# Access order of the gated state-space product in a hybrid encoder block

## The diff under test

The product walks its two inputs in the order in which they lie, i outside and n inside, and its output, which lies in token order, with a step of eight elements. Before, the output was walked in its order and the inputs with a step. Values, types, buffers and waits are the same.

```diff
@@ -1083,9 +1083,8 @@
             w = min(64, NO - 64 * t)
             for co in range(4):
                 v.wait_ge(act_done, act_at("sig", t, co))
-                tt(ys2[:, co, 512 * t:512 * t + 8 * w].rearrange("p (n i) -> p n i", i=8),
-                   sig[co][:, 0:8 * w].rearrange("p (i n) -> p n i", i=8),
-                   ysJ[:, co, :, 64 * t:64 * t + w].rearrange("p i n -> p n i"), MUL, "ys2", t, co)
+                tt(ys2[:, co, 512 * t:512 * t + 8 * w].rearrange("p (n i) -> p i n", i=8),
+                   sig[co][:, 0:8 * w].rearrange("p (i n) -> p i n", i=8), ysJ[:, co, :, 64 * t:64 * t + w], MUL, "ys2", t, co)
 
         def squares_summed(t):
```

## The program it belongs to

```python
ys = s5_bidirectional(u, ...)                       # (b, l, 512), float32
ys = jax.nn.gelu(ys, approximate=False)
ys = ys * jax.nn.sigmoid(ys @ w_glu[i].astype(F32)) # the product that is changed
mixed = jnp.concatenate([rms_norm(attn, norm_attn_g[i]), rms_norm(ys, norm_ssm_g[i])], axis=-1)
x = x + (mixed.astype(x.dtype) @ w_out[i]).astype(x.dtype)
```

## Where the time went without the edit

| | before |
|---|---|
| median of 3 runs | 1038.41 us (1036.56 to 1051.78) |
| the profiled execution's own time | 1037.94 us |
| its span, slowest core | 1036.4 us (cores 1027.2 to 1036.4) |
| TensorE busy | 820.8 us, 79% |
| VectorE busy | 765.3 us, 74% |
| ScalarE busy | 548.7 us, 53% |
| GpSimd busy | 208.0 us, 20% |
| gating stage | about 377 to 406 us of the span |
| chain that ended last | PE 62%, DVE 14%, issue 9%, ACT 8% |

### Profiler output for the unedited kernel

How to read it: one execution, slowest core, us unless ns; L and a number is a source line. 1 busy time by engine, 2 the same in 40 slices (tenths; PEclk the granted TensorE clock), 3 DMA queues, 4 the chain that set the end, 5 groups by cost and what they waited for, 6 DMA issues and landing times.

```text
span 1036.4 us, 18328 instructions; the slowest of 8 cores (1027.2 to 1036.4 us)
## 1 busy us (share of the span) xinstructions
PE 820.8 (79%) x5850; PEld 451.3 (44%) x5894; DVE 765.3 (74%) x1292; ACT 548.7 (53%) x970; POOL 208.0 (20%) x226
## 2 busy tenths in 40 slices
PE   0779986345546356877876999999999999999996
PEld 0335543334434224333333555555555554444443
DVE  2787788899999538777774899999999997233323
ACT  4546665574765044677774666666666665111112
POOL 1012110120101031000000354445444444000000
PEclk9989999567687577899898999999999999999999
DMA  8855373707147854633331143444333342133233
GB/s 271 261 190 161 119 218 88 103 1 145 52 91 138 182 149 85 140 122 123 123 122 62 21 61 53 62 61 62 50 45 47 55 62 62 41 122 117 89 121 121
DMA packets 72557, 108.82 MB, mean 105 GB/s; under 512 B 9856, under 2 KB 49712, under 8 KB 72464
## 3 DMA queue, kind: packets, MB, share of 16 engines
q1 hardware_dynamic: 40256, 72.97, 25.6%
q0 software_dynamic: 31776, 34.55, 17.5%
q10 hardware_dynamic: 432, 0.14, 0.1%
HBM read 96.85 MB, written 29.66 MB: 122 GB/s over the span
## 4 chain that ended last, share of the span: by engine, by line
PE 62%; DVE 14%; issue 9%; ACT 8%; DMA 3%; SPq 1%; POOL 1%; DVEq 0%; ACTq 0%; POOLq 0%
PE wide L723 29%; PE wide L733 15%; PE wide L412 4%; DVE mm L752 4%; PE wide L675 3%; DVE x1t L758 2%; ACT PT L1195 2%; DVE mm L1009 2%; PE wide L426 2%; PE psb L356 1%; PE wide L406 1%; ACT h2b L1195 1%; PE wide L645 1%; DMA angb<-pos 1%; PE wide L569 1%
## 5 line engine op out<-in xcount | busy, mean ns | idle before, releaser
L723 PE MATMUL wide<-h2T,wub 128*128 128x412 bf16 (+1 forms) x1760 | 310.0, 339 | 1.6 <-ACT h2T L1195 1.6
L758 DVE SCALAR_TENSOR_TENSOR cv<-wide,cw,cv 128x410 f32<-128x410 f32 (+1 forms) x440 | 282.4, 644 | 32.6 <-ACT cv L1195 8.4
L723 PEld LDWEIGHTS wide<-h2T,wub 128*128 128x128 bf16 x1760 | 171.3, 97 | 140.1 <-issue 4.0
L1195 ACT ACTIVATE cv<-wide,cb,cw 128x410 f32<-128x410 f32 (+1 forms) x220 | 152.2, 692 | 111.0 <-PE wide L723 111.0
L733 PE MATMUL wide<-wdn,actT 128*128 128x512 bf16 x689 | 151.2, 379 | 2.9 <-DMA wdn<-w_down 2.2
L1606 POOL TENSOR_TENSOR actT<-cv,cv 128x410 bf16<-128x410 f32 (+1 forms) x110 | 116.1, 1055 | 174.7 <-ACT cv L1195 137.9
L733 PEld LDWEIGHTS wide<-wdn,actT 128*128 128x128 bf16 x704 | 68.8, 98 | 85.2 <-issue 2.3
L752 DVE TENSOR_TENSOR x<-wide,x1r 128x512 f32<-128x512 f32 x32 | 22.1, 692 | 96.8 <-DMA x1r<-x_scr 64.4
L1195 ACT ACTIVATE stat<-stat,epsc 128x1 f32<-128x1 f32 x16 | 4.7, 294 | 108.3 <-DVE stat L752 108.3
L1195 ACT ACTIVATE cv<-cv 128x410 f32<-128x410 f32 (+1 forms) x110 | 58.6, 533 | 0.0
L412 PE MATMUL wide<-hT,w_in_bf 128*128 128x512 bf16 x216 | 51.1, 379 | 2.7 <-DVE hT L915 2.2
(11 more groups left out here) (176 smaller groups left out, 1211.5 us busy)
## 6 DMA issues: line engine op xcount, KB each, us to landing
xt<-x SPq DMA_DIRECT2D x32, 512.0 KB, 8.4
wub<-w_up POOLq DMA_DIRECT2D x22, 512.0 KB, 9.0
xc<-x SPq DMA_DIRECT2D x17, 512.0 KB, 4.0
x_scr<-x1t POOLq DMA_DIRECT2D x17, 512.0 KB, 4.7
x1r<-x_scr SPq DMA_DIRECT2D x16, 512.0 KB, 3.7
y<-yo SPq DMA_DIRECT2D x32, 256.0 KB, 2.1
wdn<-w_down POOLq DMA_DIRECT2D x22, 256.0 KB, 3.8
wst<-w_in SPq DMA_DIRECT2D x8, 640.0 KB, 15.7
```

The source lines that it names most:

```text
L723: ins = pe.matmul(pf[:, 0:n + 2], wub[(p // 2) % 2 * 2 + gv][:, k, p % 2 * 128:p % 2 * 128 + 128], h2T[:, k, 1 + t0:3 + t0 + n], start=(k ...
L758: v.scalar_tensor_tensor(out=out, in0=a, scalar=s, in1=b, op0=op0, op1=op1).then_inc(dve_done, dve_up(*key))
L1195: a.activation(out=out, in_=in_, func=func, **how).then_inc(act_done, act_up(*key))
```

## On the chip

Slower: a run takes 2.9% more time than it did.

The changed kernel took 1074.53 us (median of 4 runs, 1063.63 to 1094.38) against 1038.49 us before (4 runs, 1036.56 to 1051.78), a ratio of 1.0294 (95% interval 1.0224 to 1.0364): slower, where a small gain was forecast. Every ratio here is formed from the single runs rather than the medians and leaves out runs in which the cores of one die were clearly slower at a lower clock (here the one of 1094.38 us), so it is not the quotient of the two medians.

What follows compares the result with a forecast made beforehand. The prediction took VectorE to bound the gate stage: 5.4 us saved on sixteen products, of which 3 to 5 us, likeliest 4.2, leave the path, giving 1034.2 us, between 1030.5 and 1039.0.

Steps and rivals of the forecast that it cites:

- VectorE bounds the stage: Gate stage, 381 to 405 us of the span: VectorE sets the pace, with TensorE waiting 5.6 us and ScalarE 7.2 us.
- only nine or so of the sixteen full products lie on the path: Gate stage: the chain holds nine or so full products and some small ones, so 3 to 5 us come off.
- The reads in order: Gate products on VectorE: contiguous float32 reads bring a product to about 0.65 us, 0.34 less, 5.4 us on sixteen.
- TensorE would set the pace in the middle turns: Gate stage: with VectorE quicker, TensorE's gates and squares take the pace there; 4.2 us of 5.4 reach the end.
- The writes with a step: Product outputs on VectorE: bfloat16 writes with a step of 16 bytes were expected to cost no more than ordered ones.
- The way to the other side: Gate products: stepped 2-byte writes cost more than strided reads did, 1.3 us a product, adding 5 us, for 1043.5 us.
- What follows only shifts: Attention, projection and feed-forward after the gate stage: start earlier by as much as the stage saves; nothing there gets shorter.

## Review

### Why the prediction was wrong

The main cause of the measured outcome: the product now writes bfloat16 elements 16 bytes apart, and a product of 512 elements takes 2.3 us of VectorE instead of 0.99, on an engine that sets the pace of its stage. VectorE's twenty products went from 18.6 to 40.5 us, and the stage became 21 us longer. In a second series of runs the whole kernel lost just that, 21.6 us (1059.95 against 1038.37).

- **VectorE bounds the stage, but only nine or so of the sixteen full products lie on the path.** The first half was right, the second too cautious. The chain of the profile names seven full products, but what is added to or taken from any of them reached the end. The stage, from the first to the last start of a product, took 23.1 us before, 17.0 with reads and write in order, 39.4 with every product done a second time in the old order, and 44.3 with the change in the second series: 6.1 less, 16.3 and 21.2 more. The kernel took 5.4 less, 16.4 and 21.6 more.
- **The reads in order save about 0.34 us a product, 5.4 us in sum.** Right in its own terms. With the reads of the change and the write put in order (which leaves the tokens in another order than the later stages expect, with the same work), a product took 0.62 us, 0.37 less, and the kernel 5.4 us less than before (1032.95 us, ratio 0.9948 with an interval of 0.9932 to 0.9964). The prediction took the 5.4 down to 4.2 because TensorE would set the pace in the middle turns. In that trace VectorE never waited from its first product to the end of the stage, so it did not; the kernel's time alone, 3.7 to 7.1 us less, does not tell the two values apart.
- **The writes with a step cost no more than ordered ones, as they are one access for each element where the reads are two, and 16 bytes is short.** This is the step that failed. Counting accesses missed twice. The two stepped reads together cost hardly more than one: in a tail put behind the last output of the kernel before, with nothing else running, four products took 2.50 us in order, 3.82 with one input stepped and 3.87 with both. And a write is not priced like a read: the same four took 9.22 us with bfloat16 written 16 bytes apart. The prediction rested this step on no row, and no row it had read held a VectorE write with a step; the whole sign hung on it.
- **The way to the other side was named, and priced too low.** The prediction gave a slow write 1.3 us a product and the kernel 1043.5 us. The mechanism is that one; the price is 2.3 us. Sixteen products at 2.3 instead of 0.99 are 21 us, for about 1059 us, which is what the second series showed. The range ended at 1039.0 us, below even the prediction's own figure for this side, and slower by over 2% had a chance of 0.01: a term without any measurement behind it had been treated as all but sure.
- **What follows only shifts.** Right within about 3 us: from the last product's start to the start of the feed-forward stage it was 160.4 us before and 162.9 after on core 0, and the feed-forward matmuls ran from 564.4 to 874.0 before, from 603.4 to 914.0 after.
- **The rest of the 36 us between the first medians.** In the first trace of the changed kernel two cores had a granted clock of 0.81 from 100 to 150 us, where the kernel before had 0.97 and 1.00, and reached the gate stage 15.4 and 15.9 us late. In the second series the same change had 0.97 to 1.00 there on all cores and ended at 1048.3 to 1057.8 us, and the trace with the products doubled had 0.97 to 1.00 too. So the changed access order does not by itself bring the low clock. What did is open, and so is whether a longer stage makes it likelier: of the four executions with doubled products one took 1066.19 us, with four cores at mean clocks of 0.876 to 0.889, and left no trace.

The tail tells something of what a write with a step is priced by. Float32 outputs cost nothing at 8 bytes from one to the next, and 3.80 and 3.85 us for four at 16 and 32 bytes. Bfloat16 outputs cost nothing at 4 bytes, 4.70 us at 8, and 8.7 to 9.3 us from 16 bytes to 128. The Trainium skill (page "Advanced Engine Details and Errata", section "SBUF Cachelines") speaks of lines of 16 bytes, and of at least two accesses to a line as the condition for full speed. The float32 rows agree: two to a line ran at 2.50 us for four, one to a line at 3.80. The bfloat16 rows agree only in part: two to a line already took 4.70 us, and one to a line 9.22, so there the measurement decides: of the bfloat16 forms with a step only the one with four elements to a line ran at full speed.

The first products of a stage also take longer than the rest, 2202 ns at most against a median of 1075 before, 3636 against 2650 after, while GpSimd reads the same data for its casts. The Trainium skill (page "SBUF — State Buffer", section "Who interferes with whom") says that a VectorE instruction with two SBUF inputs contends with a GpSimd instruction that reads SBUF. The traces agree. In the kernel before, the first product began 1.26 us before GpSimd's fourth cast ended and took 2.20 us; in the changed kernel again 1.26 us before, and took 3.64; with reads and write in order 1.27 us before, and took 1.86. Less that overlap the three come to 0.94, 2.38 and 0.59 us, about what a product costs there with nothing beside it, as if it had stood still until the cast was done. The fifth cast, of 128x512, began behind it and took 1.42, 2.34 and 1.07 us in the three, while the four casts before it, four times as large, took 1.89 us each in all of them. That is why the five casts went from 8.76 to 9.69 us. No run takes the casts away, so this is read from the times alone.

### What to carry to other kernels

On VectorE, when one side of such a product must be stepped widely, step the float32 inputs and keep the bfloat16 output in order: with two stepped inputs 512 elements took 0.97 us, with a bfloat16 output at a step of eight 2.3, all in order 0.62. The time of a stepped write followed not the number of accesses but the elements' width and how close together they fall; if no row of the trace shows one, measure it alone first, and give its side a real chance until then. And look at the spans and clocks of every core before a difference is put down to a change: part of the first 36 us came with a low early clock on some cores, which a second trace of the same change did not show.

### What was not expected of the hardware

- The product of two float32 inputs with a stepped bfloat16 write: 0.64 us for 512 elements at a step of 2 elements, 1.18 at 4, 2.3 at 8, 2.2 at 16, 2.3 at 32 and at 64. From 16 bytes on, the distance hardly matters.
- The same in float32: 0.63 us at a step of 2, 0.95 at 4, 0.96 at 8.
- A second stepped input is nearly free beside a first (3.87 against 3.82 us for four).
- The record of the instruction behind a product with a stepped write begins further inside the product's and is longer: the first diagonal behind the first eight products has 0.49 us in the changed kernel and 0.29 before, the next ones 0.30. It begins 0.38 us before the products' end (396.29 + 19.61 = 415.90) and ends 0.11 behind it; before, it began 0.10 ahead of their end (390.35) and ended 0.19 behind it. So the longer record is overlap, and no cost of it is shown. Core 0, before and after:

```profile
390.25 0.29 DVE L1097 SCALAR_TENSOR_TENSOR diag<-wide,ident_f 128x128 f32<-128x128 f32 x1
...
415.52 0.49 DVE L1096 SCALAR_TENSOR_TENSOR diag<-wide,ident_f 128x128 f32<-128x128 f32 x1
...
415.94 0.30 DVE L1096 SCALAR_TENSOR_TENSOR diag<-wide,ident_f 128x128 f32<-128x128 f32 x1
```
